# Gathering every cached page from GpSimd's queue, first halves of a pair of batches ahead of second halves

## The chip, the cores and the metric

The kernel runs on one core of one Trainium2 chip. The metric is the device time of one execution in microseconds (us); less is better. The engines named below are TensorE (PE, with its weight loads as PEld), VectorE (DVE), ScalarE (ACT), GpSimd (POOL) and SyncE (SP). SP and POOL can both start DMA transfers; POOL's transfers here are indirect ones, which read rows whose numbers stand in a table in SBUF.

## What is computed

Two trunk layers of a hybrid decoder are computed for a prompt of 1024 tokens and for a sample group of 8 batches with 8 new tokens each. Only one part of it matters here: the attention of the sample group, whose keys and values lie in a paged cache in HBM.

```python
PAST_LEN = 2048; PAGE_SIZE = 128          # 16 pages per batch
N_KV = 4; HEAD_DIM = 64; N_HEADS = 8
...
def dsa_sample(q, k, v, qi, ki, wi, cache_k, cache_v, cache_kidx, page_table, layer):
    ...                                   # an indexer picks at most 256 keys per query
    kg = jnp.where(is_new, take_rows(k, nidx), cache_k[layer, phys, off].astype(k.dtype))
    vg = jnp.where(is_new, take_rows(v, nidx), cache_v[layer, phys, off].astype(v.dtype))
    return sparse_attend(q, kg, vg, ok)
```

The kernel reads all 16 pages of each batch and masks the keys that were not picked. A page with its keys and its values is 128 rows of 512 floats, 256 KB, and 128 pages are read in each layer.

## The kernel before

A loop over two layers runs blocks one after the other, each closed by a barrier of all engines: indexer, mixer, attention (`attend_block`), output projection (`out_block`, L1872), cross-attention and MLP. `attend_block` deals with the prompt's attention and with the sample group's in turn. The prompt's eight query tiles are cut into four parts (tiles 0 to 3, 4 and 5, 6, 7), and the eight batches into four pairs. Pair bp follows part bp: TensorE's stream is `prompt(bp)`, then `sample_scores(bp)`, two last `values` steps of the prompt, then turns (transposes) and `sample_values(bp, g)` for g from 0 to 4, and `sample_out(bp)` (L1625 to L1641).

The pages of a pair lie in four places, `KV[n][half]`: n is the batch of the pair, half is 0 for its pages 0 to 7 and 1 for its pages 8 to 15. There is one set of places, so the pages of the next pair can be fetched only when this pair has read its own. `sample_values` counts this on the semaphore `s_zp`: once after g = 1, when the first halves have been read, and once after g = 4, when the second halves have been read (L1618). `place_free(eng, b, half)` (L1478) makes an engine wait for the count of the pair before.

Two queues fetch. SP loads the first halves: per pair it reads 16 page numbers into registers, waits with `place_free(sp, b, 0)`, and starts 16 direct DMAs (L1491), counted on `s_kv`. POOL gathers the second halves: for every batch it waits with `place_free(pool, b, 1)` and starts 8 indirect DMAs of one page each (L1502), counted on two of the semaphores `s_kvp`. In this block POOL does nothing else but one memset (L1497), and SP does nothing else at all.

`sample_scores(bp)` (L1560) has five steps k of 512 keys (the last has 64). Steps 0 and 1 read the first halves, steps 2 and 3 the second halves, step 4 the new keys. Before step 0 TensorE waits for all 16 first-half pages of the pair (L1569), before step 2 for all 16 second-half pages (L1567). Each step is a matmul that spreads the mask (L1573) and eight that multiply keys (L1583). DVE then takes the minimum of each step (L1751), ACT takes the exponential of all 2112 columns in one instruction (L1685), TensorE turns the result (L1603) and multiplies it with the values (L1616).

Of the kernel before, what the change touches and what calls it, by code (L numbers as in the profile page):

```python
# [31 lines left out]
P = 128  # L32
D = 1024
DEPTH = 2
SEQ = 1024
DB, DT = 8, 8
# [5 lines left out]
NPG = PAST // PAGE  # L42
NPHYS = DB * NPG * 5 // 4
# [65 lines left out]
def build(nc, i, o):  # L109
    ctx = ExitStack()  # L110
    with ctx:
# [7 lines left out]
        pages = ctx.enter_context(nc.sbuf_tensor("pages", [1, DB * NPG], I32))  # L119
        krow = ctx.enter_context(nc.sbuf_tensor("kidx_rows", [P, 2 * NPG + 1], I32))  # L120
        kvrow = ctx.enter_context(nc.sbuf_tensor("kv_rows", [P, DB * NPG], I32))
# [1 line left out]
        sems, stacks, rest = [], [ctx], {}  # L123

        s_kit = ctx.enter_context(nc.semaphore("cached_kidx"))
        s_kvp = [ctx.enter_context(nc.semaphore(f"kv_gathered{n}")) for n in range(3)]

        def sem(name):
            s = stacks[-1].enter_context(nc.semaphore(name))
# [129 lines left out]
        with nc.Fori(0, DEPTH) as layer:  # L259
            env["layer"] = layer  # L260
            with nc.sbuf_tensor("arena_rest", [P, NARENA - NHEAD], F32) as rest["f32"]:
                with own_semaphores():
                    index_block(env)
                    mixer_block(env)
                    attend_block(env)
                with own_semaphores():
                    out_block(env)
                    cross_block(env)
            with (own_semaphores(), nc.sbuf_tensor("ffn_raw", [P, FFN_RAW], F32) as rest["f32"],
                  nc.sbuf_tensor("ffn_parts", [P, FFN_PARTS], F32R) as env["parts"]):  # L270
                ffn_block(env)
# [1156 lines left out]
def attend_block(e):  # L1428
    nc, i, o, at, bank, tcol, sem, layer = (e[k] for k in ("nc", "i", "o", "at", "bank", "tcol", "sem", "layer"))
# [6 lines left out]
    KV = [[at(r, x, NPG // 2, 512) for x in (0, 4096)] for r in ("W", "C")]  # L1436
# [29 lines left out]
    chunks_until = [of_unit[limit[k] - 1][-1] + 1 for k in range(4)]  # L1466
    groups_until = [groups_of[limit[k] - 1][-1] + 1 for k in range(4)]

    s_kv = [sem(f"kv_cached{n}") for n in range(2)]
    s_kp = e["s_kvp"]  # L1470
    s_ss, s_tt, s_ex, s_sc, s_tg, s_ga, s_pv, s_ye = (sem(n) for n in (
        "s_done", "s_masked", "s_exp", "p_scaled", "p_turned", "p_copied", "pv_done", "y_copied"))
# [5 lines left out]
    def place_free(eng, b, half):  # L1478
        if b >= 2:
            eng.wait_ge(s_zp, 2 * (b // 2 - 1) + half + 1)  # L1480

    with nc.Block() as block:
        @block.sync
        def _(sp):
            for b in range(0, DB, 2):
                ids = [[sp.value_load(e["pages"][0:1, bb * NPG + pg:bb * NPG + pg + 1], min_val=0, max_val=NPHYS - 1)
                        for pg in range(NPG // 2)] for bb in (b, b + 1)]
                place_free(sp, b, 0)
                for n in range(2):
                    for pg in range(NPG // 2):  # L1490
                        sp.dma_start(KV[n][0][:, pg, :],  # L1491
                                     i["kv"][bass.ds(layer * NPHYS + ids[n][pg], 1)].rearrange("n p w -> (n p) w")
                                     ).then_inc(s_kv[n], 16)

        @block.gpsimd
        def _(pool):
            pool.memset(at("U", 1024, DB * 64), 0.0).then_inc(s_qz, 1)  # L1497
            for b in range(DB):
                place_free(pool, b, 1)
                for pg in range(NPG // 2):  # L1500
                    j = b * NPG + NPG // 2 + pg
                    pool.indirect_dma_start(  # L1502
                        KV[b % 2][1][:, pg, :], None, i["kv"].rearrange("n p w -> (n p) w"),
                        bass.IndirectOffsetOnAxis(ap=e["kvrow"][:, j:j + 1], axis=0),
                        bounds_check=DEPTH * NPHYS * P - 1).then_inc(s_kp[b % 2], 16)

        @block.tensor
        def _(pe):
# [51 lines left out]
            def sample_scores(bp):  # L1560
                for k in range(5):
                    a, m = 512 * k, 5 * bp + k
                    b = min(a + 512, LS)
                    if k in (0, 2):
                        for bb in (2 * bp, 2 * bp + 1):
                            if k:
                                pe.wait_ge(s_kp[bb % 2], layer * (16 * 8 * 4) + 16 * 8 * (bb // 2 + 1))  # L1567
                            else:
                                pe.wait_ge(s_kv[bb % 2], 16 * 8 * (bb // 2 + 1))  # L1569
                    if m >= 4:  # L1570
                        pe.wait_ge(s_zd, m - 3)
                    hf, k0 = (slice(0, NS), a) if a < HALF else (slice(NS, P), a - HALF)
                    pe.matmul(bank(m % 4, b - a), e["spread"][hf, bp, :], M16[hf, MSAMP + k0:MSAMP + k0 + b - a],  # L1573
                              start=True, stop=False, skip_group_check=True)
                    for b2 in range(2):
                        for pair in range(2):
                            r0 = 32 * (2 * b2 + pair)
                            keys, out = kT[:, pair, SEQ:TOK], bank(m % 4, b - a)[r0:r0 + 32, :]
                            if a < PAST:
                                j = a // PAGE  # L1580
                                keys = KV[b2][j // 8][:, j % 8:j % 8 + 4, pair * P:(pair + 1) * P]
                                out = out.rearrange("p (j s) -> p j s", s=PAGE)
                            ins = pe.matmul(out, QA[:, 2 * bp + b2, pair, :], keys,  # L1583
                                            start=False, stop=True, skip_group_check=True)
                    ins.then_inc(s_zs, 1)
# [39 lines left out]
            for bp in range(DB // 2):  # L1625
                prompt(bp)
                if bp == 0:
                    pe.wait_ge(s_qa, 1)
                pe.wait_ge(s_tt, 2 * chunks_until[bp])
                sample_scores(bp)  # L1630
                for q in (groups_until[bp] - 2, groups_until[bp] - 1):
                    values(q)
                pe.wait_ge(s_ga, groups_until[bp])
                for g in range(5):
                    sample_turn(bp, g)
                    if g == 1:
                        pe.wait_ge(s_ye, parts[bp][1])
                    if g:
                        sample_values(bp, g - 1)
                sample_values(bp, 4)  # L1640
                sample_out(bp)  # L1641
# [1012 lines left out]
```

## Time and profile before

| | us |
|---|---|
| median of 3 runs | 4244.15 |
| lowest, highest run | 4241.81, 4248.46 |
| the profiled execution | 4248.55 |
| its span, first to last instruction | 4246.7 |
| PE busy | 3840.8 (90%) |
| DVE busy | 2057.7 (48%) |
| POOL busy | 1171.1 (28%) |
| ACT busy | 978.3 (23%) |

The busy times are those of the profiled execution, and so are all rows of the last section ahead of the prediction. Times in those rows count from the start of the span. The two attention blocks lie at about 672 to 908 us and at about 2778 to 3014 us. The mean TensorE clock granted over the span was 0.924 of full speed.

### The profile page before, as it was taken

The numbers are of one execution on the slowest core, as the hardware profiler recorded it, in microseconds if no ns is written. First come the engines' busy times: TensorE is split into PE (matmuls) and PEld (weight loads), VectorE is DVE, ScalarE is ACT, GpSimd is POOL, SyncE is SP. The second block draws the span as 40 slices with busy tenths as digits, with TensorE's granted clock in tenths as the row PEclk, the third lists the DMA queues.
The fourth block names the chain that finished last, engine by engine and source line by source line (L and its number), as shares of the span: only waits on it lengthen the run. The fifth ranks groups of instructions, "written<-read, shape, count | busy, mean of one in ns | idle before, by whom it ended". The sixth has DMA issues, their size and how long they took to land. (4 is left out here: it accounts for less than half of the span.)

```text
span 4246.7 us, 50144 instructions
## 1 busy us (share of the span) xinstructions
PE 3840.8 (90%) x18986; PEld 2644.4 (62%) x18986; DVE 2057.7 (48%) x4149; ACT 978.3 (23%) x1930; POOL 1171.1 (28%) x1043
## 2 busy tenths in 40 slices
PE   6899977889897999999879999878898989999996
PEld 4344564444466988889643445644445578889985
DVE  5799564533044333333667994555221443333335
ACT  3201134420132221112231012344211221111222
POOL 3014672313023112122330155622130322122113
PEclk9899957989998999999979999579899989999998
DMA  3111002460211111111020110034602121111101
GB/s 141 41 44 39 14 1 86 160 220 21 79 40 60 49 50 40 40 40 43 6 96 26 41 45 6 1 135 149 202 0 80 40 80 40 40 40 40 56 33 42
DMA packets 143022, 254.97 MB, mean 60 GB/s; under 512 B 24577, under 2 KB 76162, under 8 KB 142594
## 3 DMA queue, kind: packets, MB, share of 16 engines
q1 hardware_dynamic: 130562, 215.00, 14.8%
q0 software_dynamic: 12288, 37.76, 2.6%
q8 instruction: 98, 1.61, 0.2%
q14 instruction: 74, 0.61, 0.0%
HBM read 231.31 MB, written 21.42 MB: 60 GB/s over the span
## 5 line engine op out<-in xcount | busy, mean ns | idle before, releaser
L2403 PE MATMUL ps<-ffn_parts 128*128 128x512 f32 (+1 forms) x3456 | 801.7, 391 | 7.4 <-DVE arena L2533 7.4
L2393 PE MATMUL ps<-ffn_parts 128*128 128x384 f32 (+1 forms) x4608 | 778.6, 329 | 23.0 <-POOL ffn_parts L2478 23.0
L2393 PEld LDWEIGHTS ps<-ffn_parts 128*128 128x128 f32 x4608 | 774.3, 189 | 28.2 <-POOL ffn_parts L2478 23.9
L2403 PEld LDWEIGHTS ps<-ffn_parts 128*128 128x128 f32 (+1 forms) x3456 | 623.4, 182 | 174.7 <-DVE arena L2533 24.3
L2533 DVE TENSOR_TENSOR arena<-arena,ps 128x1024 f32<-128x1024 f32 (+1 forms) x288 | 351.2, 1219 | 342.3 <-PE ps L2403 338.2
L889 PE MATMUL ps<-arena,arena_rest 128*128 128x512 f32 (+1 forms) x1152 | 379.5, 492 | 3.7 <-PEq L445 2.7
L2483 POOL TENSOR_TENSOR ffn_parts<-arena,ffn_parts 128x1024 fp32r<-128x1024 f32 x64 | 153.9, 2404 | 607.5 <-ACT ffn_parts L2437 607.5
L899 PE MATMUL ps<-arena_rest,arena 128*128 128x512 f32 (+3 forms) x864 | 318.7, 526 | 2.3 <-ACT arena_rest L1072 2.3
L889 PEld LDWEIGHTS ps<-arena,arena_rest 128*128 128x128 f32 x1152 | 191.7, 193 | 193.5 <-issue 192.1
L322 DVE TENSOR_SCALAR_CACHE_REDUCE arena_rest<-arena_rest,small 128x384 bf16<-128x384 f32 (+4 forms) x330 | 278.8, 875 | 2.1
L1941 PE MATMUL ps<-arena_rest,arena 128*128 128x512 f32 (+1 forms) x576 | 256.0, 604 | 20.7 <-DMA arena_rest<-in_w_out 20.7
L2525 DVE TENSOR_TENSOR arena<-arena 128x384 f32<-128x384 f32 (+1 forms) x96 | 77.1, 828 | 363.8 <-ACT arena L2456 363.8
L899 PEld LDWEIGHTS ps<-arena_rest,arena 128*128 128x128 f32 (+1 forms) x864 | 157.7, 185 | 142.3 <-issue 130.9
L1865 POOL TENSOR_TENSOR arena<-arena,arena_rest 128x1024 f32<-128x1024 f32 (+1 forms) x34 | 79.7, 2345 | 493.3 <-DVE arena L1857 493.3
L2437 ACT CAST ffn_parts<-arena 128x1024 fp32r<-128x1024 f32 x64 | 67.1, 1049 | 640.6 <-PE ps L2403 618.3
L1502 POOL DMA_INDIRECT arena_rest<-in_kv,kv_rows x128 | 135.4, 1058 | 277.4 <-PE ps L1616 239.7
L1941 PEld LDWEIGHTS ps<-arena_rest,arena 128*128 128x128 f32 (+1 forms) x576 | 106.9, 188 | 159.8 <-issue 137.1
L318 DVE TENSOR_SCALAR_CACHE_REDUCE arena_rest<-arena_rest,small 128x1088 bf16<-128x1088 f32 (+1 forms) x132 | 168.0, 1310 | 2.4
L949 PE MATMUL ps<-arena_rest 64*128 64x64 f32 (+2 forms) x1088 | 127.6, 405 | 45.4 <-POOLq L1263 23.7
L2478 POOL TENSOR_TENSOR ffn_parts<-arena,ffn_parts 128x512 fp32r<-128x512 f32 x64 | 82.2, 1295 | 305.9 <-ACT ffn_parts L2434 305.9
L2525 DVE TENSOR_TENSOR ffn_raw<-ffn_raw 128x384 f32<-128x384 f32 (+1 forms) x96 | 48.4, 532 | 241.9 <-ACT ffn_raw L2456 241.9
L2478 POOL TENSOR_TENSOR ffn_parts<-ffn_raw,ffn_parts 128x512 fp32r<-128x512 f32 x64 | 84.7, 1334 | 280.0 <-ACT ffn_parts L2434 280.0
(299 smaller groups left out, 4951.4 us busy)
## 6 DMA issues: line engine op xcount, KB each, us to landing
arena_rest<-in_kv SPq DMA_DIRECT2D x128, 256.0 KB
arena<-in_w_down SPq DMA_DIRECT2D x32, 1024.0 KB, 7.6
arena_rest<-in_w_in SPq DMA_DIRECT2D x10, 2048.0 KB, 8.1
ffn_raw<-in_w_up SPq DMA_DIRECT2D x16, 1024.0 KB, 5.9
arena<-in_w_up SPq DMA_DIRECT2D x16, 1024.0 KB, 5.9
out_y_prompt<-arena SPq DMA_DIRECT2D x3, 4096.0 KB, 15.9
arena<-out_y_prompt SPq DMA_DIRECT2D x2, 4096.0 KB, 24.8
arena_rest<-in_mem_kT SPq DMA_DIRECT2D x16, 512.0 KB, 7.1
```

Of the source, the lines that this page charges most:

```text
L318: ch.mark(dve.tensor_scalar(M16[:, moff:moff + w], S[:, off:off + w], thr[:, i:i + 1], None, op, ALU.add, accum_out=cnt[:, i:i + 1]))
L322: ch.mark(dve.tensor_scalar(M16[:, moff:moff + w], S[:, off:off + w], thr[:, i:i + 1], None, op, ALU.add, accum_out=cnt[:, i:i + 1]))
L889: ins = pe.matmul(ps[:, (f % 2) * 1536 + a:(f % 2) * 1536 + b], buf[:, k, c * P:(c + 1) * P], XT[:, k, a:b], start=(k == 0), stop=(k == KC ...
L899: ins = pe.matmul(bank(6 + u % 2, w)[0:R, :], XT[:, k, tcol(t)], buf[:, k, c0:c0 + w], start=(k == 0), stop=(k == KC - 1))
L949: ins = pe.matmul(second(ps[0:R, a:a + R], m), lhs[part, c, cols], second(rhs[part, c, cols], m), start=True, stop=True)
L1502: pool.indirect_dma_start(KV[b % 2][1][:, pg, :], None, i["kv"].rearrange("n p w -> (n p) w"), bass.IndirectOffsetOnAxis(ap=e["kvrow"][:, ...
L1941: ins = pe.matmul(bank(2 * (t % 2) + a)[0:R, :], YT[:, k, tcol(t)], WO[:, k, 512 * a:512 * a + 512], start=(k == 0), stop=(k == KC - 1))
L2393: ins = pe.matmul(bank(3 * c + b, y - x), w[:, k, :], h[:, k, x:y], start=(k == 0 and h is HH and w is WH), stop=(k == KC - 1 and w is WL))
L2403: ins = pe.matmul(bank(b0 + a)[0:R, :], u[:, c, tcol(t)], d[:, c, 512 * a:512 * a + 512], start=(c == 0 and u is UH and d is DH), stop=(c ...
L2478: pool.tensor_tensor(WL[:, ks, :], WU[n][:, ks, c * P:(c + 1) * P], WH[:, ks, :], ALU.subtract).then_inc(s_uh, 1)
L2483: pool.tensor_tensor(DL[:, c, :], WD[:, c, :], DH[:, c, :], ALU.subtract).then_inc(s_dl, 1)
L2533: dve.tensor_tensor(X[0:R, t, :], X[0:R, t, :], ps[0:R, b0:b0 + 1024], ALU.add).then_inc(s_ad, 1)
```

## The change

SP's part of the block is removed, with its semaphores `s_kv`. POOL gathers all pages. Its loop goes over pairs of batches; for each pair it waits until the first halves are free, starts 16 gathers into both batches' first halves, then waits until the second halves are free and starts 16 gathers into those. There are now four semaphores `s_kvp`: 0 and 1 for the first halves, 2 and 3 for the second halves, and TensorE's two waits in `sample_scores` look at these.

```diff
-        s_kvp = [ctx.enter_context(nc.semaphore(f"kv_gathered{n}")) for n in range(3)]
+        s_kvp = [ctx.enter_context(nc.semaphore(f"kv_gathered{n}")) for n in range(4)]
...
-    s_kv = [sem(f"kv_cached{n}") for n in range(2)]
     s_kp = e["s_kvp"]
...
-        @block.sync
-        def _(sp):
-            for b in range(0, DB, 2):
-                ids = [[sp.value_load(e["pages"][0:1, bb * NPG + pg:bb * NPG + pg + 1], min_val=0, max_val=NPHYS - 1)
-                        for pg in range(NPG // 2)] for bb in (b, b + 1)]
-                place_free(sp, b, 0)
-                for n in range(2):
-                    for pg in range(NPG // 2):
-                        sp.dma_start(KV[n][0][:, pg, :],
-                                     i["kv"][bass.ds(layer * NPHYS + ids[n][pg], 1)].rearrange("n p w -> (n p) w")
-                                     ).then_inc(s_kv[n], 16)
-
         @block.gpsimd
         def _(pool):
             pool.memset(at("U", 1024, DB * 64), 0.0).then_inc(s_qz, 1)
-            for b in range(DB):
-                place_free(pool, b, 1)
-                for pg in range(NPG // 2):
-                    j = b * NPG + NPG // 2 + pg
-                    pool.indirect_dma_start(
-                        KV[b % 2][1][:, pg, :], None, i["kv"].rearrange("n p w -> (n p) w"),
-                        bass.IndirectOffsetOnAxis(ap=e["kvrow"][:, j:j + 1], axis=0),
-                        bounds_check=DEPTH * NPHYS * P - 1).then_inc(s_kp[b % 2], 16)
+            for bp in range(0, DB, 2):
+                for half in range(2):
+                    place_free(pool, bp, half)
+                    for b in (bp, bp + 1):
+                        for pg in range(NPG // 2):
+                            j = b * NPG + half * (NPG // 2) + pg
+                            pool.indirect_dma_start(
+                                KV[b % 2][half][:, pg, :], None, i["kv"].rearrange("n p w -> (n p) w"),
+                                bass.IndirectOffsetOnAxis(ap=e["kvrow"][:, j:j + 1], axis=0),
+                                bounds_check=DEPTH * NPHYS * P - 1).then_inc(s_kp[2 * half + b % 2], 16)
...
                             if k:
+                                pe.wait_ge(s_kp[2 + bb % 2], layer * (16 * 8 * 4) + 16 * 8 * (bb // 2 + 1))
+                            else:
                                 pe.wait_ge(s_kp[bb % 2], layer * (16 * 8 * 4) + 16 * 8 * (bb // 2 + 1))
-                            else:
-                                pe.wait_ge(s_kv[bb % 2], 16 * 8 * (bb // 2 + 1))
```

## Rows read from the trace of the kernel before

**Rows 1.** Windows over the span: us, each engine's busy time, clock, DMA share.
```profile
668.00:908.00 240.00, 196.34 (x1852) 110.93 (x1852) 118.74 (x411) 108.19 (x238) 68.21 (x65) 0.90 0.42 143
...
2774.00:3014.00 240.00, 195.85 (x1853) 110.46 (x1852) 118.91 (x411) 108.29 (x239) 68.23 (x65) 0.90 0.42 143
```

**Rows 2.** Timeline of PE: start, us, line, count; values, then score steps 0 and 2.
```profile
742.36 1.40 PE L1616 MATMUL ps<-arena_rest 128*32 128x128 f32 x32
...
794.57 0.39 PE L1573 MATMUL ps<-arena_rest,cst 64*128 64x512 bf16 x1
...
805.47 1.08 PE L1616 MATMUL ps<-arena_rest 128*32 128x128 f32 x32
...
809.32 0.42 PE L1616 MATMUL ps<-arena,arena_rest 64*32 64x128 f32 x8
...
838.03 0.39 PE L1573 MATMUL ps<-arena_rest,cst 64*128 64x512 bf16 x1
...
840.66 0.39 PE L1573 MATMUL ps<-arena_rest,cst 64*128 64x512 bf16 x1
...
851.51 1.44 PE L1616 MATMUL ps<-arena_rest 128*32 128x128 f32 x32
...
888.15 0.39 PE L1573 MATMUL ps<-arena_rest,cst 64*128 64x512 bf16 x1
...
890.78 0.39 PE L1573 MATMUL ps<-arena_rest,cst 64*128 64x512 bf16 x1
```

**Rows 3.** Timeline of POOL: first and last gather of sixteen, four pairs, some between.
```profile
673.20 1.10 POOL L1502 DMA_INDIRECT arena_rest<-in_kv,kv_rows  x1 [0.55 <-issue]
...
677.24 1.01 POOL L1502 DMA_INDIRECT arena_rest<-in_kv,kv_rows  x1 [0.30 <-issue]
678.56 1.01 POOL L1502 DMA_INDIRECT arena_rest<-in_kv,kv_rows  x1 [0.30 <-issue]
...
693.15 1.01 POOL L1502 DMA_INDIRECT arena_rest<-in_kv,kv_rows  x1 [0.30 <-issue]
...
747.78 1.01 POOL L1502 DMA_INDIRECT arena_rest<-in_kv,kv_rows  x1 [53.62 <-PE ps L1616]
...
768.17 1.17 POOL L1502 DMA_INDIRECT arena_rest<-in_kv,kv_rows  x1 [0.30 <-issue]
...
810.57 1.01 POOL L1502 DMA_INDIRECT arena_rest<-in_kv,kv_rows  x1 [41.23 <-PE ps L1616]
...
817.15 1.44 POOL L1502 DMA_INDIRECT arena_rest<-in_kv,kv_rows  x1 [0.30 <-issue]
...
830.84 1.01 POOL L1502 DMA_INDIRECT arena_rest<-in_kv,kv_rows  x1 [0.31 <-issue]
...
856.97 1.01 POOL L1502 DMA_INDIRECT arena_rest<-in_kv,kv_rows  x1 [25.12 <-PE ps L1616]
...
877.77 1.38 POOL L1502 DMA_INDIRECT arena_rest<-in_kv,kv_rows  x1 [0.30 <-issue]
```

**Rows 4.** Timeline of SP's queue in the first attention block and behind it.
```profile
681.43 181.86 SPq L1491 DMA_DIRECT2D arena_rest<-in_kv  x64
...
910.21 0.39 SPq L1892 DMA_DIRECT2D arena_rest<-in_w_out  x1
```

**Rows 5.** Windows for the DMA (last two columns): gathers alone, both queues, behind a last gather.
```profile
676.00:681.00 5.00, 3.26 (x12) 1.59 (x12) 2.49 (x16) 2.29 (x10) 3.98 (x4) 0.50 0.68 175
...
684.00:700.00 16.00, 13.50 (x66) 6.87 (x66) 9.11 (x40) 8.34 (x26) 8.03 (x8) 0.65 1.01 374
...
834.00:835.00 1.00, 1.00 (x13) 0.66 (x11) 0.00 (x0) 0.53 (x1) 0.00 (x0) 1.00 0.07 16
```

**Rows 6.** Windows for the clock (third column from the end).
```profile
847.32:852.95 5.63, 5.30 (x77) 4.13 (x78) 0.69 (x1) 1.17 (x2) 0.00 (x0) 0.70 0.01 3
...
910.00:918.30 8.30, 0.00 (x0) 0.00 (x0) 0.23 (x1) 1.28 (x1) 0.00 (x0) 0.52 0.84 292
918.30:924.00 5.70, 5.64 (x7) 2.52 (x8) 0.00 (x0) 0.00 (x0) 0.00 (x0) 0.50 1.02 208
```

## The prediction

> **What bounds the kernel now.** The windows over the span come first. Each attention block takes 240 us, and in both of them the engines' busy times agree within 0.5 us [rows 1]; so one layer is worked out and doubled. PE is busy for 196 of the 240 us there, POOL for 68, DVE and ACT for less than half. The timeline of PE then says whether a page is ever waited for. At score step 0 (838.03) and step 2 (840.66) of pair 2 PE's rows carry no idle time ahead of them, and so it is for pairs 1 and 3 [rows 2]: every page has landed when it is asked for. PE, and what DVE and ACT hand to it, sets the length of the block; the fetches are hidden. The timeline of POOL is read last. POOL sits idle until PE frees the second halves (53.62, 41.23 and 25.12 us), and then it starts sixteen gathers in a row [rows 3]. SP meanwhile starts its sixteen [rows 4]. So the question is whether one queue can do in the time of one prompt part what two did.
>
> **What the change removes.** SP loses its 64 DMAs of the block. Nothing is gained by that: behind the last one SP has no work until the weights of the next block at 910.21, which come behind the barrier that closes this one [rows 4], and PE sets that barrier's time. I take 0.
>
> **What it moves.** POOL gets 32 gathers in a row for each pair, first halves ahead. The wait for the first halves ends earlier than the old one. In pair 1 the values step that frees them ends at 805.47 + 1.08 = 806.55, the one that frees the second halves at 809.32 + 0.42 = 809.74; the old first gather came at 810.57, 0.83 us behind its release [rows 2, 3]. The wait for second halves that now stands in the middle of the train is always fulfilled by then, since they come free 3 us behind the first. Queued behind POOL's waits are only further gathers.
>
> The length of a train: gathers follow each other every 1.31 to 1.32 us (677.24, 678.56), about 1.01 us of POOL's own time and 0.30 us of issue. Sixteen took 693.15 + 1.01 - 673.20 = 20.96 us at the quietest, 21.56 for pair 1, 21.28 for pair 2 and 877.77 + 1.38 - 856.97 = 22.18 for pair 3 [rows 3]. A train of 32 is two of these and 0.30 between. The new second sixteen run late in a prompt part or while PE stands still, for which I take 20.96, or 21.28 in pair 1. That makes 43.14, 42.54 and 43.44 us for pairs 1, 2 and 3. The landing of the last gather isn't shown by itself: POOL is done at 830.84 + 1.01 = 831.85 and from 834 on the DMA moves only 16 GB/s [rows 3, 5]. I take 2.0 us, with 1.6 and 2.3 as ends.
>
> Pair by pair, with the release read off the row, second halves landed at:
> - Pair 0: the train starts at 673.20 as before and has landed by about 718. In pair 2 step 2 stands 856.97 - 840.66 = 16.3 us ahead of POOL's next first gather; by the same distance it stands near 731.5 in pair 0 [rows 2, 3]. No wait.
> - Pair 1: released at 742.36 + 1.40 = 743.76; + 0.83 + 43.14 + 2.0 = 789.7. Step 2 asks at 794.57 [rows 2]: 4.8 us to spare, hidden by the prompt's part. If that cover goes, each us of train beyond it is paid.
> - Pair 2: released at 806.55; + 0.83 + 42.54 + 2.0 = 851.9. Step 2 asks at 840.66: **11.3 us late**.
> - Pair 3: released at 851.51 + 1.44 = 852.95; + 0.83 + 43.44 + 2.0 = 899.2. Step 2 asks at 890.78: **8.4 us late**.
>
> The first halves are in time everywhere: in pair 2 they land at about 806.55 + 0.83 + 21.3 + 2.0 = 830.7 and are asked for at 838.03; in pair 3 at 878.0 and 888.15 [rows 2]. The delay of pair 2 moves release and demand of pair 3 alike, so the two add up. Behind PE's new wait stand steps 2 to 4, the last values of the prompt, the turns, and with them DVE's minima, ACT's exponential and the next prompt part; nothing else is there for PE to do, so the wait goes into the time whole. That is 19.7 us a layer, **39.4 us** for two. With quiet trains throughout (42.22) and 1.6 us of landing it is 10.5 + 6.8 = 17.3 a layer, 34.6 in all; with trains as slow as pair 3's first sixteen (44.66) and 2.3 us it is 13.7 + 10.0 = 23.7, or 47.4 in all.
>
> **The clock.** A stall of some 10 us costs PE its clock. The nearest row is the start of the next block, where PE has no work from 910 to 918.3: it then worked for 5.70 us (busy 5.64) at a granted clock of 0.50, the 1.2 GHz level, before 2.4 GHz came back [rows 6]. Steps 2 to 4 take 3.08 us at full speed (840.66 to 843.74), so they lose nearly 3 us. What follows is partly slow already: in the 5.63 us up to the release in pair 2 the clock was 0.70 [rows 6]. If it stayed at 0.50 until then, steps 2 to 4 would lose 3.1, the last values 0.9, and the 5.30 busy us 5.30 x 0.70 / 0.50 - 5.30 = 2.1, together 6.1 us; I use this end for pair 3 too. The other end is 0, if the clock holds. I take 4 us a stall, nearer to the row of the next block: 8 a layer, **16 us** in all, between 0 and 24.4.
>
> **The sum** is 39.4 + 16 = 55.4 us. The profiled execution took 4248.55 us (span 4246.7 and 1.85 around it), so it would become 4304.0. It lies 4.4 us above the median of the runs shown; carried to that median, 4244.15 + 55.4 gives about 4300.
>
> **Rivals.**
> *Not slower.* The transfers themselves are not the limit: with both queues at work the DMA moved 374 GB/s, with gathers alone 175 at a share of 0.68 [rows 5]. Were gathers faster once SP no longer competes, the trains would fit. Pair 2 needs its last gather done by 840.66 - 2.0, which from 807.38 on is a period of (31.28 - 1.01) / 31 = 0.98 us; at or below this nothing waits, and the time is 4244, give or take 5. Against it stands that the period was 1.32 us at 677, before SP had started anything (681.43) [rows 3, 4]: it is POOL's own. I give it 5%. The Trainium skill's page "DMA: Bandwidth & Descriptors", section "Issuing engines are not separate DMA queues", would have it so: all queues end on the same 16 DMA engines, and more issuing engines save only the issue time, "usually small relative to the DMA itself". Here the trace speaks against the last part, since POOL is occupied for 1.32 us for a page that both queues together move in 0.70 us.
>
> *Stalls, but no loss of clock.* 4244.15 + 39.4 = 4284. For it: the clock rises and falls late in these blocks. Against it: the row behind the 10 us gap [rows 6]. 14%.
>
> *Gathers in each other's or DVE's way.* The slowest gather took 1.44 us of POOL's time rather than 1.01 [rows 3]. If all did, a train would take 31 x 1.74 + 1.44 = 55.4 us; pairs 1, 2 and 3 would wait 7.4, 24.1 and 20.4 us, and the time would be 4244.15 + 104 + 16 = 4364. Against it: only some rows are slow, and none by more. 6%. The Trainium skill's page "SBUF — State Buffer", section "Who interferes with whom", says that a DVE instruction which takes both ports locks POOL out, which would speak against this change; the rows show at most those 0.43 us.
>
> That the change doesn't do what it says leaves no room: POOL's queue is in the order written, and PE's two waits name the new semaphores.
>
> **How the numbers follow.** The forecast has 70%, the clock that holds 14%, slow gathers 6%, not slower 5%, and 5% are for what I don't see (a mixture, or a cost to DVE). The range takes the bounds of the forecast, 34.6 + 0 and 47.4 + 24.4: 4278 to 4317, which contains the second rival too. A measurement of this kernel can tell about 0.2%, 8.5 us, from no change. Slower by more than that: 94%; within: 5%; faster: 1%.
>
> **What would show it.** In the profile after, POOL's first gather of pairs 1 to 3 comes some 3 us sooner behind PE's values, and 32 follow without a gap for 42 to 44 us. SP has no row in the block. PE has an idle time of some 11 us ahead of step 2 of pair 2 and some 8 us in pair 3, ended by a DMA into the pages, and none in pairs 0 and 1; the granted clock behind them is 0.50 for several us. Each block takes about 268 us, and the rest is as before. The prediction is wrong if the period of the gathers is below 1.1 us or if PE finds the second halves there; in size it is wrong if pair 1 waits as well.

## The result and the profile after

| | before | after |
|---|---|---|
| median, us (4 runs each) | 4245.92 | 4291.99 |
| lowest, highest run | 4241.81, 4248.46 | 4289.85, 4293.87 |
| ratio, 95% interval | | 1.0111 [1.0095, 1.0127] |
| the profiled execution | 4248.55 | 4291.55 |

The change costs 46.1 us by the medians and 43.0 us between the two profiled executions. The page of after gives the span, the busy times and, as packets, MB and share, POOL's DMA queue:

```profile
span 4289.7 us, 49626 instructions
PE 3843.1 (90%) x18986; PEld 2640.0 (62%) x18986; DVE 2059.0 (48%) x4149; ACT 978.9 (23%) x1930; POOL 1302.5 (30%) x1171
...
q0 software_dynamic: 22528, 71.32, 5.9%
```

PE has the same 18986 instructions and the same busy time as before within 2.3 us, so most of the 43 us are time in which it stood still. POOL has 128 instructions more and is busy 131.4 us longer, 1.03 us for each added gather.

The timeline of POOL (start, us, then the idle time ahead and what ended it) shows the trains; it answers to [rows 3]. For pairs 1 to 3 the first and the last of 32 gathers stand here, and for pair 2 the second too:

```profile
746.42 1.01 POOL L1491 DMA_INDIRECT arena_rest<-in_kv,kv_rows  x1 [28.83 <-PE ps L1605]
...
788.41 1.01 POOL L1491 DMA_INDIRECT arena_rest<-in_kv,kv_rows  x1 [0.30 <-issue]
809.36 1.01 POOL L1491 DMA_INDIRECT arena_rest<-in_kv,kv_rows  x1 [19.94 <-PE ps L1605]
810.68 1.01 POOL L1491 DMA_INDIRECT arena_rest<-in_kv,kv_rows  x1 [0.30 <-issue]
...
850.71 1.01 POOL L1491 DMA_INDIRECT arena_rest<-in_kv,kv_rows  x1 [0.31 <-issue]
870.12 1.01 POOL L1491 DMA_INDIRECT arena_rest<-in_kv,kv_rows  x1 [18.40 <-PE ps L1605]
...
911.84 1.01 POOL L1491 DMA_INDIRECT arena_rest<-in_kv,kv_rows  x1 [0.30 <-issue]
```

The trains last 789.42 - 746.42 = 43.0, 42.4 and 42.7 us, and each starts when PE has read the first halves of the pair before. The timeline of PE answers to [rows 2]. It shows the values step that releases pair 2's train, score steps 0 and 1 of pair 2, and then step 2 of pairs 2 and 3, in the first layer and in the second:

```profile
807.44 1.08 PE L1605 MATMUL ps<-arena_rest 128*32 128x128 f32 x32
...
840.11 0.39 PE L1562 MATMUL ps<-arena_rest,cst 64*128 64x512 bf16 x1
841.42 0.39 PE L1562 MATMUL ps<-arena_rest,cst 64*128 64x512 bf16 x1
...
854.48 0.58 PE L1562 MATMUL ps<-arena_rest,cst 64*128 64x512 bf16 x1 [11.68 <-issue]
...
915.55 0.58 PE L1562 MATMUL ps<-arena_rest,cst 64*128 64x512 bf16 x1 [8.53 <-issue]
...
2980.98 0.58 PE L1562 MATMUL ps<-arena_rest,cst 64*128 64x512 bf16 x1 [9.00 <-issue]
...
3041.91 0.58 PE L1562 MATMUL ps<-arena_rest,cst 64*128 64x512 bf16 x1 [8.38 <-issue]
```

Steps 0 and 1 of pair 2 carry no idle time, and step 2 carries 11.68 us. The four waits sum to 37.6 us. The timeline calls what ended them "issue"; the view of the gathers' own line names PE as waiting for them once, 11.7 us, and ties no other wait to them. That it was the gathers each time follows from the place, right behind the wait for the second halves, and from the distance: the last gather leaves POOL at 850.71 + 1.01 = 851.72 and PE goes on 2.76 us later; in pair 3 it is 2.70 us, and in the second layer 2.74 and 2.54.

### The profile page after: what moved, and what is told of

The parts are those of the page before. It is cut to its first block and busy times, and to the rows that moved or that the text cites. A ratio compares the mean times of both kernels' runs of the same rounds, so it can differ in the third digit from the quotient of the medians.

```text
span 4289.7 us, 49626 instructions
## 1 busy us (share of the span) xinstructions
PE 3843.1 (90%) x18986; PEld 2640.0 (62%) x18986; DVE 2059.0 (48%) x4149; ACT 978.9 (23%) x1930; POOL 1302.5 (30%) x1171
## 3 DMA queue, kind: packets, MB, share of 16 engines
q1 hardware_dynamic: 112130, 181.44, 12.4%
## 5 line engine op out<-in xcount | busy, mean ns | idle before, releaser
L1491 POOL DMA_INDIRECT arena_rest<-in_kv,kv_rows x256 | 264.9, 1035 | 211.1 <-PE ps L1605 134.4
```

Of the source, the lines that this page charges most:

```text
L1491: pool.indirect_dma_start(KV[b % 2][half][:, pg, :], None, i["kv"].rearrange("n p w -> (n p) w"), bass.IndirectOffsetOnAxis(ap=e["kvrow"][ ...
```

## The experiments

The theory is that of the prediction: an indirect gather occupies POOL for 1.32 us, whatever the DMA could do; 32 in a row take longer than the prompt part that should cover them; the rest is waited for whole by PE ahead of step 2, and each stop costs some clock on top. The rivals are that the DMA sets the pace, that moving the fetches to one queue costs by itself, and that the stops cost no clock. Each experiment was run beside the kernel before, whose median then was 4249.2 to 4249.9 us.

**Half the bytes.** Each gather fetches only the keys, 256 of a row's 512 floats; the values aren't loaded. POOL's instructions are as many as in after.

```diff
-  KV[b % 2][half][:, pg, :], None, i["kv"].rearrange("n p w -> (n p) w"),
+  KV[b % 2][half][:, pg, 0:256], None, i["kv"].rearrange("n p (h w) -> (n p h) w", h=2),
...
+  ch(dve.tensor_scalar(kvrow[:, :], kvrow[:, :], 2.0, None, ALU.mult))
```

> The changed kernel with one edit: each of its 32 gathers per pair moves 256 of the 512 floats of a row, the keys alone, so half the bytes in as many instructions with as many rows. The cached values are left out, so the sample group's attention is not the reference's. Theory (POOL's own time per gather, 1.32 us whatever it moves, sets the train): PE still waits about 11.7 and 8.5 us ahead of score step 2 of pairs 2 and 3, and the time stays at 4292 us, give or take 4. Rival (the transfers on POOL's queue set it): the train halves to some 21 us, both waits vanish, and the time is 4246 to 4250 us.

It took 4296.88 us against 4249.93 beside it, 1.0117 [1.0100, 1.0134]. The same 30 us in the windows of after and of this kernel (us, busy time of PE, PEld, DVE, ACT and POOL, granted clock, DMA share, GB/s), then all gathers of each by their line (shortest, median and longest in ns):

```profile
820.00:850.00 30.00, 21.59 (x186) 12.41 (x186) 11.60 (x33) 13.87 (x28) 23.22 (x23) 0.96 0.71 199
...
L1491 POOL DMA_INDIRECT arena_rest<-in_kv,kv_rows x256: 1007/1012/1339, 675.5 to 3038.4; - x128
```

```profile
820.00:850.00 30.00, 21.59 (x186) 12.41 (x186) 11.62 (x33) 13.87 (x28) 23.22 (x23) 0.96 0.33 99
...
L1492 POOL DMA_INDIRECT arena_rest<-in_kv,kv_rows x256: 1006/1012/1439, 675.6 to 3038.4; - x128
```

Half the bytes went through in the same time: 99 instead of 199 GB/s, with the same 23 gathers and the same 1012 ns. The waits stayed too (10.88, 8.58, 10.95 and 8.62 us). The time lies 1 us above the range expected; against the kernel before beside it that is 47.0 us, where whole rows cost 46.1. The DMA doesn't set the pace; POOL's price of a gather does, and it doesn't depend on the bytes. All these gathers have 128 rows, so whether the price goes by the instruction or by the row isn't shown.

**All pages by SP.** The order and the semaphores are those of after, but the queue is SP's, with direct DMAs. POOL loads none.

```diff
-                    place_free(pool, bp, half)
...
-                            pool.indirect_dma_start(
-                                KV[b % 2][half][:, pg, :], None, i["kv"].rearrange("n p w -> (n p) w"),
...
+        @block.sync
...
+                    place_free(sp, b, half)
+                    for n in range(2):
+                        for pg in range(NPG // 2):
+                            sp.dma_start(KV[n][half][:, pg, :],
```

> All 32 pages of a pair are loaded by SP's direct DMAs, first halves ahead, and POOL loads none: the change mirrored. Theory (it is POOL's time per gather and not the one queue): SP's queue delivers 32 pages in about 22 us at the 374 GB/s seen with both queues, so no wait of PE at step 2 of any pair and 4246 us, give or take 5. Rival (one queue for all pages is too little, whichever it is): waits of 5 us or more in pair 2 and 4265 us or more.

It took 4247.40 us, 0.9994 [0.9984, 1.0003] of before. The loads by their line (ns again), and step 2 of pair 2 in the timeline of PE:

```profile
L1495 SPq DMA_DIRECT2D arena_rest<-in_kv x256: 332/333/1423, 682.7 to 2987.3; - x128
...
841.15 0.39 PE L1565 MATMUL ps<-arena_rest,cst 64*128 64x512 bf16 x1
```

SP's median load takes 333 ns to issue, and step 2 waits for nothing. So one queue is enough, if its price per page is small. The 22 us expected for the 32 pages were not met, though. The timeline of SP has the loads of pair 2:

```profile
805.84 26.53 SPq L1495 DMA_DIRECT2D arena_rest<-in_kv  x32
```

Sixteen start by 814.3, some 0.56 us apart, and the next only at 823.6: in between SP reads their page numbers into registers (the places were free by 809.4). The last load starts at 831.8 and lands 5.9 us later. That makes 31.9 us, and 3.4 us to spare ahead of step 2. This kernel changes the engine and the kind of DMA together; a direct DMA started by POOL was not tried.

The Trainium skill's page "DMA: Bandwidth & Descriptors", section "Issuing engines are not separate DMA queues", says that starting DMAs on several engines saves only the time to start them, usually small against the transfer. With SP's 0.33 us beside a median of 5.0 us from issue to landing this case agrees; POOL's 1.32 us a gather is not small, since it sets the length of the train.

**Fewer gathers in the train.** SP loads the first 8 pages (then only the first 4) of the first halves of the pair's even batch, and POOL's train has 24 (28) instead of 32. The diff is that with 8; the other has 4 in its place.

```diff
+                place_free(sp, b, 0)
+                for pg in range(8):
+                    sp.dma_start(KV[0][0][:, pg, :],
...
-                        for pg in range(NPG // 2):
+                        for pg in range(0 if half or b % 2 else 8, NPG // 2):
```

> The changed kernel, but SP loads the 8 first-half pages of the even batch of each pair again, so POOL gathers 24 pages per pair. Theory (32 gathers of 1.32 us are too long for the time from release to demand): a train of 24 takes 31.5 to 32.4 us, its last page of pair 2 lands at 840.9 of the old time axis where 840.66 is asked for, pair 3 is in time; wait of 0 to 1 us in pair 2, time 4246 to 4250 us. Rival (second halves standing behind first halves on one queue cost a fixed time, however many there are): 4270 us or more.

> As the run with 24 gathers, but SP loads only 4 pages per pair and POOL gathers 28. Theory: a train of 37.0 us in pair 2 and 38.2 in pair 3; waits of 5.7 and 3.2 us, 17.8 us in both layers, and with some 2 us a layer for the clock the time is 4264 to 4268 us. The rival of a fixed cost: 4285 us or more.

With 24 the time was 4247.48 us, 0.9995 [0.9985, 1.0004]; with 28 it was 4273.24 us, 1.0055 [1.0039, 1.0072]. The timeline of PE with 24, the only wait in each layer:

```profile
845.31 0.37 PE L1576 MATMUL ps<-arena_rest,cst 64*128 64x512 bf16 x1 [0.61 <-issue]
...
2948.12 0.37 PE L1576 MATMUL ps<-arena_rest,cst 64*128 64x512 bf16 x1 [0.89 <-issue]
```

And with 28:

```profile
849.03 0.58 PE L1577 MATMUL ps<-arena_rest,cst 64*128 64x512 bf16 x1 [3.55 <-issue]
...
904.96 0.58 PE L1577 MATMUL ps<-arena_rest,cst 64*128 64x512 bf16 x1 [5.35 <-issue]
...
2967.56 0.58 PE L1577 MATMUL ps<-arena_rest,cst 64*128 64x512 bf16 x1 [5.23 <-issue]
...
3023.45 0.37 PE L1577 MATMUL ps<-arena_rest,cst 64*128 64x512 bf16 x1 [1.94 <-issue]
```

A train that is four gathers shorter ends 4 x 1.32 = 5.3 us sooner. From 37.6 us that leaves 16.5 for the four waits, and they sum to 16.1. One by one they don't fit so well (6.4, 3.2, 3.7 and 3.1 us by this reckoning), so the sum owes something to luck: PE comes to step 2 between 1.3 us earlier and 2.8 us later, counted from the start of the train, than it does in after. What holds each time is that PE goes on 2.6 to 2.9 us behind the last gather. Eight gathers fewer take 10.5 us off each wait, more than pair 3 had, and leave 1.2 of the 11.68 in pair 2, where 0.61 was found; in layer 2 they leave nothing of 9.00, where 0.89 was found. The waits are what is left of the train behind the prompt part. The time of 28 missed its range of 4264 to 4268 by 5 us. It is 23.3 us above before, 7 us more than its waits. Counted from one `sample_out` to the next, as explained below, pairs 2 and 3 take 8.3 and 3.5 us longer than before in layer 1, 9.2 and 3.9 in layer 2, and pair 1 of layer 2 takes 1.9 longer without a wait.

**One wait of the two.** SP again loads 8 pages, but only in pair 3, so that only pair 2 waits (first kernel), or only in pair 2, so that only pair 3 does (second, with 2 in the list `EASED`).

```diff
+    EASED = [3]
...
+                if b // 2 not in EASED:
+                    continue
...
-                        for pg in range(NPG // 2):
+                        for pg in range(0 if half or b % 2 or b // 2 not in EASED else 8, NPG // 2):
```

> The changed kernel with pair 3 eased: SP loads 8 first-half pages of pair 3 alone, so POOL's train there is 24 gathers and PE should wait in pair 2 only. Theory (a stall costs its wait, and the clock on top depends on what stands behind it: in pair 2 the steps, turns and values up to the next release take 2.5 us longer after the wait): waits of 9 to 12 us in pair 2 of each layer, none in pair 3, 23 to 29 us over the kernel before. Rival (every stall costs the same 4 us of clock on top): 28 to 31 us over it, and the steps behind the wait take 4 us longer than before.

> The changed kernel with pair 2 eased in the same way, so PE should wait in pair 3 only (and 0.6 to 0.9 us in pair 2, as with 24 gathers). Theory (behind pair 3's wait the rest of the stage runs at the 2.4 GHz level and takes 0.6 us less than before, so the clock costs nothing there): waits of 8 to 9 us in pair 3, 16 to 20 us over the kernel before. Rival (4 us of clock on top of each stall): 25 us or more over it.

They took 4277.40 us, 1.0064 [1.0048, 1.0079], and 4267.91 us, 1.0053 [1.0038, 1.0069], beside 4249.16. The excess of the first, 28.2 us, lies in the theory's range and in the rival's, so its time decides nothing; from the wait's end to the end of `sample_out` it is 2.5 and 2.8 us slower than before, nearer to the theory's 2.5 than to the rival's 4. The second, 18.8 us, lies in the theory's range alone. The two excesses sum to 47.0, and the change itself costs 46.1: the two waits add up, as far as intervals some 13 us wide can tell. To place the costs, take `sample_out` as a mark, since it closes each pair. The timeline of PE has these rows for pairs 1, 2 and 3 of the first layer, in before:

```profile
810.29 0.33 PE L1623 MATMUL ps<-cst,arena_rest 128*128 128x128 f32 x1 [0.55 <-DVE arena_rest L1783]
...
856.68 0.33 PE L1623 MATMUL ps<-cst,arena_rest 128*128 128x128 f32 x1 [0.53 <-DVE arena_rest L1783]
...
907.74 0.33 PE L1623 MATMUL ps<-cst,arena_rest 128*128 128x128 f32 x1 [0.54 <-DVE arena_rest L1783]
```

and in after:

```profile
812.26 0.33 PE L1612 MATMUL ps<-cst,arena_rest 128*128 128x128 f32 x1 [0.55 <-DVE arena_rest L1772]
...
873.01 0.33 PE L1612 MATMUL ps<-cst,arena_rest 128*128 128x128 f32 x1 [0.53 <-DVE arena_rest L1772]
...
931.80 0.33 PE L1612 MATMUL ps<-cst,arena_rest 128*128 128x128 f32 x1 [0.53 <-DVE arena_rest L1772]
```

From mark to mark pair 2 went from 46.39 to 60.75 us and pair 3 from 51.06 to 58.79. Both layers, and the two kernels, worked out in the same way (in brackets PE's wait ahead of step 2):

| us longer than before | pair 2, layers 1 and 2 | pair 3, layers 1 and 2 |
|---|---|---|
| after | 14.36 (11.68), 14.39 (9.00) | 7.73 (8.53), 7.72 (8.38) |
| only pair 2 waits | 14.43 (9.05), 14.90 (10.49) | -0.90 (none), 0.20 (none) |
| only pair 3 waits | 0.67 (0.92), 1.66 (0.81) | 7.71 (8.46), 10.41 (10.65) |

Pair 2 pays more than its wait and pair 3, in the row of after, slightly less. Part of the surplus of pair 2 is a prompt part that was slower ahead of the wait (by 2.7 us in layer 2 of after, by 2.8 and 1.5 where only pair 2 waits). The rest is the clock behind the stop, whose size the prediction had wrong; the windows for it stand in the next section. The 10.41 us of the last cell exceed 7.71 by 2.7: that train was 0.9 us longer, and behind the wait the turns and values ran at a granted clock of 0.82 instead of 1.00, which took 1.7 us more. In the windows of this kernel, first and second layer from step 2 of pair 3 to its last values:

```profile
901.10:904.20 3.10, 3.05 (x14) 0.54 (x18) 0.54 (x1) 0.00 (x0) 0.00 (x0) 0.50 0.03 5
...
909.60:917.40 7.80, 6.93 (x153) 5.24 (x153) 1.80 (x4) 1.43 (x3) 0.00 (x0) 1.00 0.01 2
3015.70:3018.80 3.10, 3.08 (x14) 0.56 (x18) 0.56 (x1) 0.00 (x0) 0.00 (x0) 0.50 0.02 5
...
3024.20:3033.60 9.40, 8.26 (x153) 6.36 (x153) 1.75 (x4) 2.05 (x5) 0.00 (x0) 0.82 0.01 2
```

**More stops.** POOL waits once, for the second halves, and then gathers batch by batch, both halves of the even batch and then both of the odd one. PE then stops twice a pair: at step 0 for the odd batch's first half, and at step 2 for its second.

```diff
-  for half in range(2):
-      place_free(pool, bp, half)
-      for b in (bp, bp + 1):
+  place_free(pool, bp, 1)
+  for b in (bp, bp + 1):
+      for half in range(2):
```

> The changed kernel with the order undone: POOL waits once for a pair's second halves and then gathers batch by batch, first and second half of the even batch, then of the odd one. Theory (start of the train plus its length): the train starts 3.2 us later, at the old place; in pair 2 PE waits about 6 us at step 0 (it needs the 24th gather) and 8 us at step 2, in pair 3 about 3 and 8; 14.5 and 11.6 us in place of 11.3 and 8.4, so 12.8 us more than the changed kernel in both layers, 4301 to 4309 us. Rival (putting first halves ahead gains nothing, as the last gather is what counts and the early release is lost elsewhere): 4292 us, give or take 3.

It took 4313.06 us, 1.0152 [1.0136, 1.0167]: above the range, some 64 us over before, and 18 more than the change where 12.8 were expected. Starting at the first release, with first halves ahead, is worth that much, and the rival's 4292 us is out. The timeline of PE, the four stops of the first layer:

```profile
846.55 0.58 PE L1562 MATMUL ps<-arena_rest,cst 64*128 64x512 bf16 x1 [7.27 <-issue]
...
856.68 0.58 PE L1562 MATMUL ps<-arena_rest,cst 64*128 64x512 bf16 x1 [5.29 <-issue]
...
908.92 0.58 PE L1562 MATMUL ps<-arena_rest,cst 64*128 64x512 bf16 x1 [6.12 <-issue]
...
919.46 0.58 PE L1562 MATMUL ps<-arena_rest,cst 64*128 64x512 bf16 x1 [5.69 <-issue]
```

With 21.5 us in the second layer the waits sum to 45.9, where 52.2 were expected: those at step 2 are shorter than 8 us, those at step 0 longer than 6 and 3. So 18 of the 64 us are no wait; after has 8.5 us of that kind (46.1 - 37.6). The marks place them (`sample_out` of pairs 1 to 3 at 811.45, 872.67 and 939.54, then at 2949.84, 3014.63 and 3079.72): beyond their waits pairs 2 and 3 pay 2.3 and 4.0 us in layer 1, 6.7 and 4.3 in layer 2. There is no one price of a stop.

**The end of the block.** The other kernels leave one wait alone: the output projection's weights start only behind the block's barrier, and PE has no work from 910 to 918.3 [rows 4, 6]. These two kernels fetch as before does, but SP starts the load inside the block: the first of its two halves when pair 3's first halves have been read, and the second behind pair 3's last values (first kernel, whose diff stands here), or the first half alone (second).

```diff
+            sp.wait_ge(s_zp, DB - 1)
+            sp.dma_start(WO[:, 0:4, :], lay(i["w_out"], layer).rearrange("l (k p) n -> p (l k) n", p=P)[:, 0:4, :]
+                         ).then_inc(e["s_wo"][0], 16)
...
+            sp.wait_ge(s_zp, DB)
+            for h in range(2):
+                for g in range(2):
+                    sp.dma_start(WO[64 * h:64 * h + 64, 4 + g:8:2, :], heads[h, g]).then_inc(e["s_wo"][1], 16)
```

> The kernel before, with the loads of the output projection's weights taken from the start of the next block to the end of SP's work in the attention block: the first half as soon as pair 3's first halves have been read, the second half as soon as its second halves have been read (they lie in the places of the even batch). Theory (in every version PE waits some 10 us for these weights behind the barrier, and SP has nothing to do until then): the first half comes 5 to 6 us earlier in each layer, PE's wait falls from 10.3 to about 5 us, time 4232 to 4238 us. Rival (the wait moves to the second half of the weights or to the residual input behind it): 4243 to 4247 us.

> The kernel before with only the first half of the output projection's weights loaded early, behind pair 3's first release; the second half stays at the start of the next block. Theory (with both halves early they share the DMA, and the first half, which PE needs first, lands late: 915.5 for a load started at 905.6): the first half lands near 912, PE's wait falls from 10.3 to 4 to 5 us, 9 to 12 us below the kernel before. Rival (the load is no faster alone, or the wait moves to the second half): 7 us below it or less, as with both halves early.

They took 4242.05 us, 0.9984 [0.9975, 0.9993] of 4249.29, and 4240.47 us, 0.9979 [0.9970, 0.9988] of 4249.16. The timeline of PE in before, where the projection starts:

```profile
918.36 9.91 PE L1941 MATMUL ps<-arena_rest,arena 128*128 128x512 f32 x16 [10.29 <-DMA arena_rest<-in_w_out]
```

in the first kernel:

```profile
916.07 44.74 PE L1945 MATMUL ps<-arena_rest,arena 128*128 128x512 f32 x96 [6.63 <-DMA arena_rest<-in_w_out]
```

and in the second, with SP's issue of the load:

```profile
907.87 0.39 SPq L1497 DMA_DIRECT2D arena_rest<-in_w_out  x1
...
917.30 8.90 PE L1944 MATMUL ps<-arena_rest,arena 128*128 128x512 f32 x16 [5.60 <-DMA arena_rest<-in_w_out]
...
927.36 32.88 PE L1944 MATMUL ps<-arena_rest,arena 128*128 128x512 f32 x76 [1.16 <-DMA arena_rest<-in_w_out]
```

Both missed what was expected, if not by much: the first its 4232 to 4238, the second its 9 to 12 us. In the first 6.63 of 10.29 us stay (7.91 of 9.97 in layer 2). In the second 5.60 stay (6.97 in layer 2), and 1.16 us of waiting for the second half come back 10 us later. The load starts earlier, but it also takes longer: from issue to landing the first half takes 8.1 and 7.8 us in before, 10.4 and 11.7 in the first kernel, 9.4 and 10.7 in the second. That the halves share the DMA can't be all of it, as in before the second half starts only 0.6 us behind the first; why stays open. Both kernels beat before, by 7.2 and 8.7 us. Their intervals overlap, so which of the two is better stays open too.

## Why the prediction was right, and where it was off

The sign, the places of the stops and what causes them came as predicted, and the time (4291.99 against 4300) came within the range. The added time was forecast as 55.4 us and is 46.1 by the medians: the waits were sized well, in part because errors cancel, and the clock was sized at four times what it cost. By its steps:

- **Nothing gained on SP.** The kernel in which SP loads all pages and the one in which it loads a quarter of them take the time of before, so SP's load is worth nothing that the intervals of 0.1% can tell.
- **The train.** 43.14, 42.54 and 43.44 us were taken, and 43.0, 42.4 and 42.7 measured. The lag from release to first gather was taken as 0.83 and is 809.36 - (807.44 + 1.08) = 0.84.
- **The landing** was taken as 2.0 us and is 2.5 to 2.8, outside the ends given, 1.6 and 2.3. The window behind a last gather [rows 5] showed when the DMA fell silent, not when PE may go on.
- **Pair 1** finds its pages: the last gather ends at 789.42, and 2.7 us later is 792.1; step 2 follows at 796.55 (predicted spare time 4.8, found 4.4).
- **The waits** were taken as 11.3 and 8.4 a layer, 39.4 in all. They are 11.68 and 8.53 in layer 1, 9.00 and 8.38 in layer 2, 37.6 in all. That this comes so close is partly luck: the landings add 2.7 us to the four waits, the shorter trains take 1.7 away, and a slower prompt part takes another 2.7. In layer 2 the prompt part ahead of pair 2 itself was slower. In the windows of after, layer 1 and layer 2, from just ahead of `sample_out` to step 0 of pair 2:

```profile
811.90:840.11 28.21, 24.10 (x190) 13.65 (x190) 17.05 (x53) 16.03 (x32) 21.77 (x21) 1.00 0.69 195
...
2938.20:2969.28 31.08, 26.93 (x189) 15.37 (x190) 17.50 (x53) 16.24 (x32) 23.88 (x23) 0.89 0.69 195
```

The granted clock was 0.89 instead of 1.00, and counted from `sample_out` (2938.72 and 812.26) step 0 came 2.7 us later. The wait was 2.7 us shorter and pair 2 equally long (14.36 and 14.39 us over before). The end of the train is fixed by its release, so what PE loses ahead of it is hidden. The slower prompt part isn't tied to the stops: with all pages by SP, where PE never stops for a page, it took 29.2 and 29.1 us from mark to step 0, against 27.7 in layer 1 of before. Its cause stays open.

- **The clock is the term that was mis-sized.** 4 us were taken for every stop, 16 in all. From step 2 to the end of `sample_out` pair 2 took 873.34 - 854.48 = 18.86 us, where before it took 857.01 - 840.66 = 16.35: 2.5 more. Pair 3 took 932.13 - 915.55 = 16.58, where before it took 908.07 - 890.78 = 17.29: 0.7 less. Layer 2 gives 2.5 more and 0.6 less, 3.7 in all. The windows of after: the stop, the restart of pair 2 and its turns and values, and for pair 3 the restart, the gap in which DVE and ACT work, and the turns and values:

```profile
847.00:854.40 7.40, 0.00 (x0) 0.00 (x0) 0.00 (x0) 0.00 (x0) 3.80 (x4) 0.53 0.66 180
854.48:859.86 5.38, 5.38 (x29) 0.94 (x31) 1.16 (x3) 0.00 (x0) 0.00 (x0) 0.50 0.00 0
864.06:873.34 9.28, 8.75 (x156) 6.47 (x156) 1.80 (x4) 1.43 (x3) 2.62 (x3) 0.82 0.13 32
915.50:918.60 3.10, 3.05 (x14) 0.54 (x18) 0.54 (x1) 0.00 (x0) 0.00 (x0) 0.50 0.02 5
918.60:924.00 5.40, 2.62 (x33) 1.19 (x31) 1.16 (x7) 2.63 (x3) 0.00 (x0) 0.95 0.00 0
924.00:932.00 8.00, 7.13 (x154) 5.34 (x154) 1.80 (x4) 1.43 (x3) 0.00 (x0) 1.00 0.01 2
```

and the windows of before over the same turns and values, pair 2 (156 matmuls) and pair 3 (154):

```profile
847.32:857.01 9.69, 8.83 (x156) 6.58 (x156) 1.80 (x4) 1.43 (x3) 0.04 (x1) 0.82 0.30 94
897.66:907.99 10.33, 9.79 (x154) 7.29 (x154) 1.80 (x4) 1.43 (x3) 0.00 (x0) 0.72 0.01 2
```

The restart at 0.50, the 1.2 GHz level, came as predicted: `sample_scores` from step 2 on is slow for 5.4 us in pair 2 and for some 3 in pair 3. What follows did not come as predicted. The turns and values had run at 0.82 and 0.72 before the change; in pair 2 they ran at 0.82 again (9.28 us instead of 9.69), so the restart was paid nearly in full, and in pair 3 at 1.00 (8.00 us instead of 10.33), so a larger loss was given back than the restart took. The prediction put the loss of the next block's start on top of stretches that were partly slow already, and reckoned only that they would get slower. It priced pair 3 at 8.4 + 4 = 12.4 us, where 7.7 were paid, and pair 2 at 15.3, where 14.4 were; so a block takes about 262 us and not 268. Why the clock rose for good in one of the two and not in the other, no run shows.

The account closes. Layer 1: waits 20.2 and clock 1.8. Layer 2: waits 17.4, the slower prompt part 2.7, clock 1.9. That is 44.0 us, and the blocks, from PE's first instruction to its last, are 21.8 and 22.1 us longer. The rest of the span is 0.9 shorter, which leaves the 43.0 between the profiled executions. The medians lie 46.1 apart, so 3 us of the result are differences between executions that the traces don't explain.

Of the rivals, *not slower* fell to the period, which stayed at 810.68 - 809.36 = 1.32 us with SP silent, and to the half rows: a gather costs POOL the same with half the bytes. *Slow gathers* fell to the median of 1012 ns; its 4364 also counts the clock of four stops where its waits make six, so by the prediction's own 4 us it should have been 8 more. *No loss of clock* forecast 39.4 us, which is nearer to the 46.1 than the 55.4 is. Its mechanism is not what happened, as the clock did fall to 0.50, but the net cost, 3.7 us by the traces, lies nearer to its 0 than to 16. The kernel where only pair 3 waits speaks for it in layer 1 (7.71 us for a wait of 8.46), the one where only pair 2 waits against it.

## What to carry to other kernels

Before fetches are gathered on one queue, multiply the issuing engine's time from one descriptor instruction to the next by their number and set the product against the stretch between release and demand; the bandwidth may be idle by half and still be of no help. A stop's price in clock can't be taken over from another place: both stretches behind the stops were partly slow before the change, and one of the two stops cost 2.5 us on top while the other gave 0.7 back. Its wait, though, can be worked out beforehand.

## What the runs showed of the hardware

- An indirect gather of 128 rows takes POOL 1.01 us, and 0.30 us pass to the next, for rows of 1 KB and of 2 KB alike. With 2 KB rows POOL's queue moved 199 GB/s by itself, where both queues together moved 374 [rows 5]. SP issues a direct load of the same page in 0.33 us, and sixteen in a row some 0.56 us apart.
- From the end of POOL's last gather to PE's next instruction 2.5 to 2.8 us pass in after.
- The clock behind a stop isn't settled by the stop alone: in the kernel where only pair 3 waits, its turns ran at 1.00 behind a stop of 8.5 us and at 0.82 behind one of 10.7. Why these differ stays open.
